# Second block of a transformer kernel: which projection of the context fills the end of the FFN, and how the 352 keys are made

**Trace summary.** How to read it: one execution, slowest core, us unless ns; L and a number is a source line. 1 busy time by engine, 2 the same in 40 slices (tenths; PEclk the granted TensorE clock), 3 DMA queues, 4 the chain that set the end, 5 groups by cost and what they waited for, 6 DMA issues and landing times.

```text
span 491.9 us, 5174 instructions; the slowest of 8 cores (479.3 to 491.9 us)
## 1 busy us (share of the span) xinstructions
PE 385.6 (78%) x1871; PEld 251.3 (51%) x1871; DVE 319.3 (65%) x555; ACT 216.0 (44%) x299; POOL 121.9 (25%) x162
## 2 busy tenths in 40 slices
PE   4599998999999889988999899899975044328464
PEld 3596875766546756655667596576455000002011
DVE  1668617888789587868787866824556796343243
ACT  3539317764946456656878744601313010000011
POOL 5002941101400100000000011002108877887000
PEclk8779998999999698999999899999996577578779
DMA  7999999998899999999999996987828999999940
GB/s 167 305 335 306 354 335 341 312 308 313 301 329 333 343 336 310 348 346 324 339 343 331 344 376 205 320 334 237 326 77 264 316 345 327 311 324 326 340 176 15
DMA packets 28569, 147.87 MB, mean 301 GB/s; under 512 B 3432, under 2 KB 3464, under 8 KB 17664
## 3 DMA queue, kind: packets, MB, share of 16 engines
q1 hardware_dynamic: 13968, 95.73, 57.5%
q0 software_dynamic: 14192, 51.12, 31.8%
q10 hardware_dynamic: 384, 0.70, 0.5%
HBM read 147.40 MB, written 0.13 MB: 300 GB/s over the span
## 4 chain that ended last, share of the span: by engine, by line
PE 37%; DMA 20%; POOL 14%; DVE 10%; issue 10%; ACT 7%; SPq 0%; POOLq 0%; DVEq 0%; ACTq 0%
PE bank L577 20%; POOL sb_tile L1820 12%; DMA sb_raw<-stream 12%; DMA sb_tile<-peer_v,sb_expert 6%; DVE sb_lo L1265 4%; ACT sb_hi L951 3%; PE bank L794 3%; PE bank L752 2%; DMA sb_ada<-ada_wT 2%; PE bank L548 2%; PE bank L604 2%; POOL sb_stat L1723 2%; PE bank L683 1%; DVE sb_ada_junk L1234 1%; ACT sb_xs_ffn L963 1%
## 5 line engine op out<-in xcount | busy, mean ns | idle before, releaser
L1265 DVE TENSOR_TENSOR sb_lo<-sb_raw,sb_hi 128x2048 fp32r<-128x2048 f32 (+2 forms) x65 | 144.6, 2241 | 26.1 <-ACT sb_hi L951 26.0
L951 ACT ACTIVATE sb_hi<-sb_raw 128x2048 fp32r<-128x2048 f32 (+2 forms) x65 | 121.0, 1878 | 31.1 <-DMA sb_raw<-stream 31.0
L925 PE MATMUL bank<-sb_tile,sb_spread 128*32 128x512 f32 x128 | 39.2, 797 | 61.8 <-DMA sb_tile<-peer_v,sb_expert 61.7
L1669 DVE CUSTOM_DVE_ANT_0 sb_dot_junk<-sb_tile,sb_h_rep 128x1024 bf16<-128x1024 f32 x32 | 39.0, 1229 | 43.8 <-DMA sb_tile<-peer_u,sb_expert 43.7
L925 PEld LDWEIGHTS bank<-sb_tile,sb_spread 128*32 128x32 f32 x128 | 5.7, 122 | 92.6 <-issue 52.9
L1775 POOL DMA_DIRECT2D sb_ada<-ada_wT x32 | 17.4, 543 | 133.8 <-DVE sb_mod L1234 133.8
L1234 DVE CUSTOM_DVE_ANT_0 sb_ada_junk<-sb_ada,sb_c_rows 128x1024 bf16<-128x1024 f32 x32 | 38.6, 1228 | 8.1 <-DMA sb_ada<-ada_wT 7.4
L577 PE MATMUL bank<-sb_hi,sb_xnT_hi 128*96 128x512 f32 (+3 forms) x96 | 38.8, 406 | 1.4 <-ACT sb_hi L951 0.9
L1820 POOL DMA_INDIRECT sb_tile<-peer_u,sb_expert x32 | 34.4, 1074 | 20.8 <-DVE sb_expert L1650 12.5
L577 PE MATMUL bank<-sb_hi,sb_xnT_lo 128*96 128x512 f32 (+3 forms) x96 | 37.3, 391 | 0.0
L577 PE MATMUL bank<-sb_hi,sb_hn_hi 128*96 128x512 f32 x88 | 36.6, 416 | 0.0
(11 more groups left out here) (365 smaller groups left out, 689.1 us busy)
## 6 DMA issues: line engine op xcount, KB each, us to landing
sb_raw<-stream SPq DMA_DIRECT2D x84, 1024.0 KB, 19.0
sb_ada<-ada_wT POOLq DMA_DIRECT2D x32, 512.0 KB, 9.6
sb_raw<-stream SPq DMA_DIRECT2D x4, 576.0 KB, 16.0
sb_raw<-stream SPq DMA_DIRECT2D x2, 768.0 KB, 19.7
sb_ctx<-ctx SPq DMA_DIRECT2D x1, 1024.0 KB, 25.8
sb_keys_T<-keys_T SPq DMA_DIRECT2D x1, 1024.0 KB, 16.1
sb_xB<-x ACTq DMA_DIRECT2D x1, 512.0 KB, 7.5
sb_xA<-x SPq DMA_DIRECT2D x1, 512.0 KB, 7.2
```

The lines of the kernel that those rows point to most:

```text
L925: ins = e.matmul(acc[h][g * OWN:(g + 1) * OWN, :], spread[:, k, :], tile[:, h * 512:(h + 1) * 512], start=k < HB, stop=k >= N_PICKS - HB)
L951: e.activation(hi_flat(i), raw_flat(i), ACT.Copy).then_inc(hi_done, 1)
L1265: e.tensor_tensor(lo_flat(i), raw_flat(i), hi_flat(i).bitcast(F32), ALU.subtract).then_inc(lo_done, 1)
L1669: e.tensor_tensor_reduce(dot_junk[k % 2], tile, h2_rep, 1.0, 0.0, ALU.mult, ALU.add, dots[:, k:k + 1]).then_inc(*u_dotted.inc(k))
```

**Timings so far.**

| what | value |
|---|---|
| median of 3 runs (lowest, highest) | 490.77 us (490.02, 498.85) |
| profiled execution: time, span of the slowest core | 493.88 us, 491.9 us |
| spans of the eight cores | 479.3 to 491.9 us |
| PE, DVE, ACT, POOL busy | 385.6, 319.3, 216.0, 121.9 us |
| mean DMA rate, HBM read | 301 GB/s, 147.40 MB |
| chain that ended last, by engine | PE 37%, DMA 20%, POOL 14%, DVE 10%, issue 10%, ACT 7% |

**Computes.**

```python
hx = modulate(rmsnorm_2(x, norm1_g), sh1, sc1)        # x: the first block's output
hc = modulate(rmsnorm_2(ctx, norm1_g), csh1, csc1)    # ctx: 256 context tokens
zx = hx @ w_in                                        # w_in: 1024 x 2048
px = zx[..., :512]                                    # pool branch
qx, kx, vx = (split_heads(zx[..., o:o + 512]) for o in (512, 1024, 1536))
zc_kv = hc @ w_in[:, 1024:2048]
kc, vc = split_heads(zc_kv[..., :512]), split_heads(zc_kv[..., 512:])
pool_x = multiscale_pool(px, pool_w, pool_scale)
attn_x = neighbourhood_attention(qx, kx, vx, kc, vc, na_rpb)
x = x + g1 * (jnp.concatenate([pool_x, attn_x], axis=-1) @ w_out)
h2 = modulate(rmsnorm_2(x, norm2_g), sh2, sc2)
x = x + g2 * peer(h2, peer_wq, peer_keys, peer_u, peer_v)
```

**Change tried.** v2 comes first in the stream, then k2, q2, p2. Context values are made where context keys were; each keeps PE's weights or tokens stationary as in the code. All 352 keys are then made transposed in one product with k2 stationary, so the halo's key rows and their transposes go. The halo's values come behind q2, ahead of `q2_T` and the scores; v2's two blocks stay in the ring until then. ACT rounds k2's first block between two steps of the modulation and p2's blocks behind `qz`; DVE's work is moved likewise.

```diff
-    for name, j in (("k2", 2), ("q2", 1), ("p2", 0), ("v2", 3)):
+    for name, j in (("v2", 3), ("k2", 2), ("q2", 1), ("p2", 0)):
...
+            def value_rows(n, tiles):
+                i = span["v2",][n]
+                kb = plan[i].kc
+                for n_term, (wait, w, xs_parts) in enumerate(products(i)):
+                    pe.wait_ge(*wait)
+                    for t in tiles:
+                        m = KEYS2[t].stop - KEYS2[t].start
+                        for k in range(kb):
+                            for x in xs_parts:
+                                ins = e.matmul(psum("v2", t)[0:m, :], x[:, n * kb + k, KEYS2[t]], w[:, k, :],
+                                               start=n == n_term == k == 0 and x is xs_parts[0], stop=n == n_term == 1 and k == kb - 1)
+                        if n == n_term == 1:
+                            ins.then_inc(*fills("v2", t))
+                return ins
+            def all_keys(n):
...
-                    for c in columns:
+                    for c in range(4):
                         for k in range(kb):
                             for x in xs_parts:
-                                ins = e.matmul(k_bank[c][:, 0:T], w[:, k, c * P:(c + 1) * P], x[:, n * kb + k, HALO:N_KEYS2],
+                                ins = e.matmul(psum("k2", c)[:, 0:N_KEYS2], w[:, k, c * P:(c + 1) * P], x[:, n * kb + k, :],
...
-            context_keys(0, range(4))
+            for t in (1, 2):
+                take("v2", t)
+            value_rows(0, (1, 2))
             gate_row("g1")
-            context_keys(1, range(0, 1))
+            value_rows(1, (1,))
             for j in range(2):
                 turn(("mix", j), [(xs_ffn[HALO_T, (4 * j + c) * P:(4 * j + c + 1) * P], c * HALO) for c in range(4)], (act_scaled if j == 0 else dve_scaled).at("mix"))
-            context_keys(1, range(1, 4))
+            value_rows(1, (2,))
...
+            pe.wait_ge(*h_split.at("x"))
+            all_keys(0).then_inc(*frees(span["k2",][0]))
+            all_keys(1)
+            release[span["k2",][1]] = full("k2", 3)
...
-            whole(token_panel(("k2",), h_parts, mix_in, (HALO_T,)))
             own_panel(("q2",), h_own, [own_copied.at("h")] * DC)
-            turn(("k2_T",), [(k_rows[:, c * P:(c + 1) * P], c * HALO) for c in range(4)], freed("k2", 0))
+            take("v2", 0)
+            value_rows(0, (0,)).then_inc(*frees(span["v2",][0]))
+            value_rows(1, (0,))
+            release[span["v2",][1]] = full("v2", 0)
+            give("v2", 0)
             turn_parts(("q2_T",), q_rows, freed("q2"))
...
             whole(token_panel(("p2",), h_parts, mix_in, (HALO_T,)))
-            value_part([(0, KEYS2[0])], False)
...
-            value_part([(1, KEYS2[1]), (2, KEYS2[2])], True)
-            release[span["v2",][-1]] = full("v2", 2)
...
             scale_first_half("mix", HALO_T, xA, xs_ffn)
+            hi_until(("k2",), -1)
             act.wait_ge(*mod_done.at("sc1"))
...
+            hi_until(("k2",), 0)
+            copy_out(v2[:, 1, :], psum("v2", 1)[:, :], "v2", 1)
             for c in (0, 2):
-                copy_out(kT2[:, c, HALO:N_KEYS2], psum("k2_ctx", c)[:, 0:T], "k2_ctx", c)
-            hi_until(("q2",), 0)
-            hi_until(("p2",), 0)
+                copy_out(kT2[:, c, :], psum("k2", c)[:, 0:N_KEYS2], "k2", c)
             copy_out(q_rows, psum("q2")[:, :], "q2")
...
-            hi_until(("v2",), 0)
+            hi_until(("p2",), 0)
             for g in range(HG):
                 act.wait_ge(*na_max.at(g))
                 e.activation(na_probs[g], psum("na_scores", g)[:, 0:N_KEYS2], ACT.Exp, bias=na_nmax[:, g:g + 1], accum_out=na_tot[:, g:g + 1]).then_inc(*gives("na_scores", g))
+            copy_out(v2[HALO_T, 0, :], psum("v2", 0)[HALO_T, :], "v2", 0)
             copy_out(px, psum("p2", 0)[HALO_T, :], "p2", 0)
-            copy_out(v2[HALO_T, 0, :], psum("v2", 0)[HALO_T, :], "v2", 0)
             hi_until(("w_out2", 0), 0)
-            copy_out(v2[:, 1, :], psum("v2", 1)[:, :], "v2", 1)
...
-            ada_chunks(ada_at_point["k2"][0:1])
+            blocks_until(("k2",), -1)
+            copy_out(v2[:, 2, :], psum("v2", 2)[:, :], "v2", 2)
+            blocks_until(("k2",), 0)
+            ada_chunks(ada_at_point["k2"])
+            blocks_until(("q2",), 0)
             for c in (1, 3):
-                copy_out(kT2[:, c, HALO:N_KEYS2], psum("k2_ctx", c)[:, 0:T], "k2_ctx", c)
...
+                copy_out(kT2[:, c, :], psum("k2", c)[:, 0:N_KEYS2], "k2", c)
             blocks_until(("p2",), 0)
-            ada_chunks(ada_at_point["k2"][3:])
```

More of the change, by code:

```diff
@@ L101 @@
     c_cols=18304, ada_rows0=9728, ada_rows1=14720,
-    warm=19584, kT2=15872, v2=17280, qz=18816, px=15872, pooled=15360, h_own=12800, q_rows=15360, k_rows=14080,
+    warm=19584, kT2=15872, v2=17280, qz=18816, px=15872, pooled=15360, h_own=12800, q_rows=15360,
     na_probs=11776, na_probs_T=14080, pool_w=14848, mix_own=1024, out_rows=5120,
@@ L439, in build @@
         h_own, mix_own = (cut(place(name, DC * OWN), OWN) for name in ("h_own", "mix_own"))
-        q_rows, k_rows = place("q_rows", 512), place("k_rows", 512)[HALO_T, :]
+        q_rows = place("q_rows", 512)
         out_rows, g1_rows = place("out_rows", D), place("g1row", D, F32, 0, "g1_rows")
@@ L810, in context_keys @@
                     pe.wait_ge(*wait)
-                    for c in columns:
+                    for c in range(4):
                         for k in range(kb):
                             for x in xs_parts:
-                                ins = e.matmul(k_bank[c][:, 0:T], w[:, k, c * P:(c + 1) * P], x[:, n * kb + k, HALO:N_KEYS2],
+                                ins = e.matmul(psum("k2", c)[:, 0:N_KEYS2], w[:, k, c * P:(c + 1) * P], x[:, n * kb + k, :],
                                                start=n == n_term == k == 0 and x is xs_parts[0], stop=n == n_term == 1 and k == kb - 1)
                         if n == n_term == 1:
-                            ins.then_inc(*fills("k2_ctx", c))
-            context_keys(0, range(4))
+                            ins.then_inc(*fills("k2", c))
+                return ins
+            pe.wait_ge(*h_split.at("ctx"))
+            for t in (1, 2):
+                take("v2", t)
+            value_rows(0, (1, 2))
             gate_row("g1")
-            context_keys(1, range(0, 1))
+            value_rows(1, (1,))
             for j in range(2):
                 turn(("mix", j), [(xs_ffn[HALO_T, (4 * j + c) * P:(4 * j + c + 1) * P], c * HALO) for c in range(4)], (act_scaled if j == 0 else dve_scaled).at("mix"))
-            context_keys(1, range(1, 4))
+            value_rows(1, (2,))
+            for t in (1, 2):
+                give("v2", t)
             for c in range(4):
-                give("k2_ctx", c)
+                take("k2", c)
+            pe.wait_ge(*h_split.at("x"))
+            all_keys(0).then_inc(*frees(span["k2",][0]))
+            all_keys(1)
+            release[span["k2",][1]] = full("k2", 3)
+            for c in range(4):
+                give("k2", c)
             mix_in = [h_split.at("x")] * DC
-            whole(token_panel(("k2",), h_parts, mix_in, (HALO_T,)))
             own_panel(("q2",), h_own, [own_copied.at("h")] * DC)
-            turn(("k2_T",), [(k_rows[:, c * P:(c + 1) * P], c * HALO) for c in range(4)], freed("k2", 0))
+            take("v2", 0)
[3 more added lines that the diff above has]
+            give("v2", 0)
             turn_parts(("q2_T",), q_rows, freed("q2"))
@@ L835, in tensor_program @@
                 keep_warm(bank, 4 if g == 0 else 0)
-                for w in (freed("q2_T"), freed("k2_T"), *[freed("k2_ctx", c) for c in range(4)]):
+                for w in (freed("q2_T"), *[freed("k2", c) for c in range(4)]):
                     pe.wait_ge(*w)
@@ L1097, in scalar_program @@
                 else:
-                    hi_until(("k2",), 0)
+                    hi_until(("v2",), 0)
                 if u == 6:
@@ L1483, in vector_program @@
                     e.tensor_tensor(h_parts.lo[:, :, HALO:N_KEYS2], h_T[:, :, HALO:N_KEYS2], h_parts.hi[:, :, HALO:N_KEYS2].bitcast(F32), ALU.subtract).then_inc(*h_split.inc("ctx"))
-                    blocks_until(("k2",), 0)
+                    blocks_until(("v2",), 0)
                 ada_chunks(ada_at_point["ffn"][u - 1:u] if u else ())
@@ L1533, in vector_program @@
             e.tensor_tensor(h_parts.lo[:, :, HALO_T], h_T[:, :, HALO_T], h_parts.hi[:, :, HALO_T].bitcast(F32), ALU.subtract).then_inc(*h_split.inc("x"))
-            ada_chunks(ada_at_point["k2"][0:1])
-            for c in (1, 3):
-                copy_out(kT2[:, c, HALO:N_KEYS2], psum("k2_ctx", c)[:, 0:T], "k2_ctx", c)
[L1537 to L1541, removed]
+            blocks_until(("k2",), -1)
[3 more added lines that the diff above has]
+            blocks_until(("q2",), 0)
+            for c in (1, 3):
+                copy_out(kT2[:, c, :], psum("k2", c)[:, 0:N_KEYS2], "k2", c)
```

(5 more changed lines are left out.)

**Predicted.** PE was taken to bound the changed part: 21.1 us off, 20.3 added, about 2.5 gone, its 3 us lead then lost, pool's weights 0.9 later. Forecast 491.8 us, range 487 to 498; no sum to the total is shown.

**After the run.** The edit cost 1.5% of the run time.

| | median of 4 runs (lowest, highest), or as named |
|---|---|
| before | 493.42 us (490.02, 498.85) |
| changed | 499.31 us (497.17, 501.12) |
| changed, profiled execution: time, span | 498.95 us, 496.7 us |

The ratio is 1.0154, with a 95% interval of 1.011 to 1.0198: the changed kernel is about 7.5 us slower. The forecast was 491.8 us and its range ended at 498. In some executions the cores of one die run at a lower clock throughout; all ratios leave these executions out, and lengths by core are given for the other, undisturbed cores.

A forecast was written before the change was run, and what follows sets the result against it.

The forecast's parts named there:

- PE's sum up to the end of p2: PE's work from the mix's transposes to p2: 21.1 us off, 20.3 added, about 2.5 of transposes and waits gone; 3 ahead.
- the transposes of the mix: Start of PE's chain, 292.10 us before: 0.9 us later, as 12 value products of 512 columns replace 12 of 256.
- the wait for the halo's split: PE waits another 1 us, because ACT's rounding of k2, 1.86 us a block, now sits inside the modulation.
- PE would be 3 us ahead at the end of p2 and would not keep it: At the end of p2 PE leads by 3 us, then loses it to px and pooled, which come late.
- the chain that was named: Behind qz: p2's high parts (3.72 us), low parts (4.48), maxima, exponentials, two copies, probabilities, two adaLN chunks; px and pooled follow.
- I get the pool's weights at 336.5 us, 0.9 later than before: End of PE's chain, 335.67 us before: the pool's weights begin at 336.5 us, a small loss.
- The ring of weight slots: v2's first block freed 16 us later, stream idles; some 10.5 MB before wq's second half at 352 us fits, narrowly, at 300 to 400 GB/s.

**Why the prediction was wrong.**

Main cause, shown: the change moved two adaLN chunks on VectorE from about 315 to about 334 us, and with them the loading of their two buffers. A later chunk, wanted at 337.8 us, had its load issued at 335.25 us on the slowest core. VectorE stood 9.1 us (7.4 to 9.1 on the eight cores) in front of the eight copies that the output projection, w_out2, needs. With these two chunks put back into VectorE's idle time, and nothing else changed, the stage from the end of the FFN to the first gather fell from 90.9 to 85.07 us, 5.8 of the 7.3 us lost. The late chunks alone, put into the kernel before, cost 4.8 us of stage. With only the waiting chunk moved behind the eight copies, its load as late as ever, the stage was 86.3 us.

VectorE took its instructions in order, and so the wait for a chunk that nothing needed soon held back copies that were ready to start: the values were there at 344.0 us, and their copies began at 348.13, right behind the chunk. The Trainium skill, "PSUM — Partial Sum Buffer", section "Engine vs sequencer instructions", says that the queues of ScalarE, VectorE and GpSimd are strictly first in, first out. The trace agrees: the copies began only when the chunk of 346.98 us was done.

Point by point:

- PE's sum up to the end of p2, right in total. The 352-column products were priced at 0.162 us each from two measured widths, 15.6 us for the 96 of the keys; a core at full clock took 15.6. Two small terms missed and cancelled: the transposes of the mix were to start 0.9 us later and started 0.1 earlier on six cores, and the wait for the halo's split was put at 1 us and was 1.8 there. On three of these six the clock fell behind that wait, so that the keys took 17.2 us, the slowest core among them.
- That PE would be 3 us ahead at the end of p2 and would not keep it, right in kind: on five cores it was 3.0 us ahead and then waited 1.4 us for px and up to 1.5 for pooled, behind the chain that was named (p2's high and low parts, maxima, exponentials, two copies, two chunks). That the time fitted so well was in part luck. The pool's weights were forecast at 336.5 us, 0.9 later than before, and began at 336.76 on the slowest core. Counted from the start of the stage that is 1.5 us later than before, on the three cores with slow keys; on the other five they began 0.1 us earlier than before.
- The step that failed: "I get the pool's weights at 336.5 us, 0.9 later than before", taken as the end of the sum. The two chunks were counted as 1.2 us of VectorE's work each, and the loads that wait for them were put at nothing, without a reason: which buffer each frees, which chunk comes next in it, and what stands behind that chunk. What the runs showed in its place is the wait of 7.4 to 9.1 us above. The link could be read in the kernel before, where POOL issued a load at 316.51 us, after 15 us of idle time that the first of the two chunks ended.
- The ring of weight slots, half right. In the changed kernel w_out2 and wq did not wait for the stream. But the check was made for the stream's own blocks and not for the small loads among them: in the crowded stream the chunk took 11.7 us to land, and 6.6 with v2's blocks released about 17 us earlier. And the stream was in time only because the kernel was late: with both costs removed, TensorE waited 2.4 to 4.7 us for wq's second half.
- Not in the sum: the clock. With the chunks put early, waits of 1.4 and 0.4 us, with 1.1 us of narrow products between them, were left ahead of the values; the sum priced such waits as themselves. After them the granted clock was 0.5 to 0.6 for some 5 us, that is for the most part 1.2 GHz in place of 2.4, and the 24 value products took 4.8 to 5.1 us for 2.94. With four idle products written ahead of each wait they took 2.94 again and the stage shortened by 2.2 us.

The account of the stage, in us: 83.6 before; 0.7 gained by the change as such (82.9 with both costs removed); 2.2 lost to the clock; 5.8 lost to the late chunks, their place ahead of the copy of pooled included; 90.9. It holds in this order of removal. In the changed kernel itself the slow values cost nothing, since they were still ready 4.1 us before their copies began on the slowest core. The 5.8 are 4.9 us by which the copies ended later, and 0.9 of w_out2 at a lower clock: behind a wait of 3.1 to 4.0 us for the copies, its last 24 products took 4.7 to 5.2 us on four cores, and 3.50 on the other four, which waited 1.8 to 2.5.

Open: with both costs removed the whole kernel was 1.0028 times the kernel before, interval 0.9977 to 1.0079, so that the 0.7 us can't be seen in the total, nor whether the wait for wq's second half takes them back. The ratios moved the same way as the stages but by less: 1.0154 in the changed kernel, 1.0086 with only the waiting chunk moved, 1.0069 with the two chunks put early. The range, 487 to 498 us, was too narrow by 1.3 us, since it rested on the same sum.

**What to carry to other kernels.**

When work is moved on an engine, follow the buffers it frees as well as its own time: a chunk of 1.2 us, put off by 17 to 19 us, made the next load late, and VectorE's order put the wait for that load in front of the critical copies. Here such work, which no one needed soon but which recycled a buffer, belonged in the first idle time of its engine, not behind the last result of a chain. A slack won on TensorE was not free to wait in either: two short waits cost 2.2 us at the lower clock, so price what follows a wait at both clocks, or keep the array busy in it. And when a long wait is taken away, look again at what it hid: here a stream that came 2.4 to 4.7 us too late.

**What the runs showed of the hardware.**

- Two waits of about 1.4 and 0.4 us, with eight 32-column products between them, were followed by 24 value products at 4.8 to 5.1 us for 2.94 on four of four cores (granted clock 0.50 in a 5 us window around their start on core 1). With waits of 0.68 and 0.38 us they took 3.8 to 5.3 us on eight cores, and with 1.4 and 1.3 to 1.5 us, in the changed kernel, 3.8 to 5.5 us on its eight. Four 512-column idle products ahead of each wait prevented it on all eight cores. A wait of 1.8 us ahead of the keys, on six cores of the changed kernel, was followed by a lower clock on three; the two cores that waited 1.2 us kept it.
- A wait of 2.2 to 4.2 us ahead of w_out2's last 24 products, with the two chunks late in the kernel before, was followed by a granted clock of 0.52 to 0.67 on seven of eight cores; the eighth had waited 3.4 us and stayed at 1.00. In the changed kernel the same wait, 1.8 to 2.5 us on four cores, left the clock at 1.00, and 3.1 to 4.0 us on the other four was followed by 0.65 to 0.67.
- One 512 KB load took 5.1 us, 6.6 us or 11.7 us from issue to use in the same stage of three kernels. The longest was in the one whose stream had stood still and started again with a full ring, at a DMA share of 0.96 and 313 GB/s.
